# A two-layer decoder trunk on one core: the products of zeros on TensorE are taken out

## The diff under test

All four calls of `keep_warm` go, and the function with them. The order of all other instructions stays, and so do the products of zeros in `open_sums`, which open accumulations.

```diff
-            def keep_warm(n):
-
-                for _ in range(n):
-                    mm(ps[:, 7, :], zeros[:, 0:P], zeros[:], start=True, stop=True)
-
...
-                if q == 0:
-                    keep_warm(14)
                 turn_normed(q, 0)
...
             def route():
 
                 pe.wait_ge(router_lo, 1)
-                keep_warm(16)
                 for t in range(2):
                     turn_normed(3, t)
-                keep_warm(6)
                 for t in range(2):
                     pe.wait_ge(xT_lo_ready, 14 + 2 * t)
...
                 last.then_inc(logits_ps, 1)
-                keep_warm(14)
 
                 pe.wait_ge(consts_in, 16)
                 pe.wait_ge(chosen_ready, 1)
```

## The computation

```python
for layer in range(DEPTH):
    h = rmsnorm(x, mix_norm_w[layer])
    x = x + hybrid_mixer(h, w_in[layer], ...)          # three branches, gates, w_out
    h = rmsnorm(x, ffn_norm_w[layer])
    if layer % 2 == 0:
        x = x + swiglu(h, w_gate, w_up, w_down)        # 1024 -> 3584 -> 1024
    else:
        x = x + moe_swiglu(h, w_router, w_gate, w_up, w_down)
return rmsnorm(x, final_norm_w)

def moe_swiglu(h, w_router, w_gate, w_up, w_down):
    logits = h @ w_router                               # 256 x 8
    top_v, top_i = lax.top_k(logits, 2)
    top_p = jax.nn.softmax(top_v, axis=-1)
    combine = jnp.sum(one_hot(top_i, 8) * top_p[..., None], axis=-2)
    out = 0
    for e in range(8):
        out = out + combine[..., e:e + 1] * swiglu(h, w_gate[e], w_up[e], w_down[e])
    return out
```

## The kernel as it stood

| | before |
|---|---|
| median of 3 runs | 1764.81 us |
| the profiled execution's own time | 1766.32 us |
| its span | 1764.4 us |
| TensorE busy | 1742.9 us (99%), 8325 products |
| VectorE busy | 1355.2 us (77%) |
| ScalarE busy | 1110.0 us (63%) |
| chain that ended last | 98% TensorE |
| mean granted TensorE clock | 0.992 of full |
| all 50 products of zeros | 379 to 634 ns each, median 536 |

### Profiler output for the unedited kernel

One profiled execution on the slowest core, in us unless ns is written; L12 is line 12 of the kernel. 1 busy time (PEld: TensorE's weight loads), 2 busy tenths in 40 slices (PEclk: granted clock), 3 DMA queues, 4 the chain that ended last, 5 costly groups with the idle time before them and its releaser, 6 DMA issues.

```text
span 1764.4 us, 24179 instructions
## 1 busy us (share of the span) xinstructions
PE 1742.9 (99%) x8325; PEld 1445.1 (82%) x8325; DVE 1355.2 (77%) x1398; ACT 1110.0 (63%) x1268; POOL 4.6 (0%) x11
## 2 busy tenths in 40 slices
PE   9999999999999999999999999999999999999996
PEld 6898888888888988878888888888888888888885
DVE  7665565454477655679899899999898999898986
ACT  4654454444446544457777777777777777777774
POOL 0000000000000000000000000000000000000000
PEclk9999999999999999989999999999999999999998
DMA  9544546555554445849999989999899999999980
GB/s 355 171 164 144 191 167 204 189 190 190 191 176 170 158 153 191 309 159 363 373 359 369 376 305 388 371 351 373 308 383 372 360 364 373 327 366 377 355 312 37
DMA packets 207351, 486.86 MB, mean 276 GB/s; under 512 B 8588, under 2 KB 8884, under 8 KB 207284
## 3 DMA queue, kind: packets, MB, share of 16 engines
q1 hardware_dynamic: 206564, 483.41, 76.2%
q10 hardware_dynamic: 720, 2.62, 0.4%
HBM read 484.96 MB, written 1.05 MB: 275 GB/s over the span
## 4 chain that ended last, share of the span: by engine, by line
PE 98%; DVE 1%; DMA 0%; ACT 0%; issue 0%; SPq 0%; DVEq 0%
PE ps L562 29%; PE ps L557 28%; PE ps L558 28%; PE ps L628 3%; PE ps L611 1%; PE ps L620 1%; PE ps L613 1%; PE ps L680 1%; PE ps L676 1%; PE ps L959 0%; PE ps L1017 0%; PE ps L960 0%; DMA raw<-in_w_in_dram 0%; PE ps L1018 0%; PE ps L633 0%; PE ps L816 0%
## 5 line engine op out<-in xcount | busy, mean ns | idle before, releaser
L408 DVE TENSOR_TENSOR w_lo<-raw,w_hi 128x1024 fp32r<-128x1024 f32 x580 | 678.3, 1219 | 183.2 <-ACT w_hi L401 181.3
L401 ACT ACTIVATE w_hi<-raw 128x1024 fp32r<-128x1024 f32 x578 | 576.7, 1055 | 255.0 <-PE ps L562 248.5
L408 DVE TENSOR_TENSOR w_lo<-deep,w_hi 128x1024 fp32r<-128x1024 f32 x336 | 391.8, 1219 | 43.8 <-ACT w_hi L401 43.5
L401 ACT ACTIVATE w_hi<-deep 128x1024 fp32r<-128x1024 f32 x336 | 334.3, 1054 | 76.5 <-PE ps L562 76.4
L557 PE MATMUL ps<-w_hi,ex_hi 128*128 128x512 f32 x896 | 355.3, 397 | 0.0
L558 PE MATMUL ps<-w_hi,ex_lo 128*128 128x512 f32 x896 | 349.3, 390 | 0.0
L562 PE MATMUL ps<-w_lo,ex_hi 128*128 128x512 f32 x896 | 276.3, 390 | 0.0
L557 PE MATMUL ps<-w_hi,xT_hi 128*128 128x512 f32 x624 | 245.2, 393 | 0.0
L558 PE MATMUL ps<-w_hi,xT_lo 128*128 128x512 f32 x624 | 243.0, 389 | 0.0
L562 PEld LDWEIGHTS ps<-w_lo,ex_hi 128*128 128x128 f32 x896 | 168.2, 188 | 36.0
L557 PEld LDWEIGHTS ps<-w_hi,ex_hi 128*128 128x128 f32 x896 | 168.3, 188 | 34.3
(11 more groups left out here) (235 smaller groups left out, 1515.5 us busy)
## 6 DMA issues: line engine op xcount, KB each, us to landing
deep<-in_moe_w_gate_dram SPq DMA_DIRECT2D x64, 1024.0 KB, 6.6
raw<-in_moe_w_down_dram SPq DMA_DIRECT2D x64, 1024.0 KB, 6.3
raw<-in_w_in_dram SPq DMA_DIRECT2D x60, 1024.0 KB, 5.1
deep<-in_moe_w_up_dram SPq DMA_DIRECT2D x56, 1024.0 KB, 7.0
raw<-in_moe_w_up_dram SPq DMA_DIRECT2D x56, 1024.0 KB, 7.3
raw<-in_moe_w_gate_dram SPq DMA_DIRECT2D x48, 1024.0 KB, 6.8
deep<-in_moe_w_down_dram SPq DMA_DIRECT2D x48, 1024.0 KB, 6.1
raw<-in_dense_w_gate_dram SPq DMA_DIRECT2D x14, 1024.0 KB, 5.0
```

Source lines behind the costliest of these rows:

```text
L401: nc.scalar.activation(w_hi[:, j % SPLIT, part], unit[:, part], ACT.Copy).then_inc(hi_ready, 1)
L408: nc.vector.tensor_tensor(w_lo[:, j % SPLIT, part], source(j)[0][:, part], w_hi[:, j % SPLIT, part].bitcast(F32), ALU.subtract).then_inc(l ...
```

## Expected

The prediction took TensorE, busy for 99% of the span, to bound the kernel. Its terms, 0.3 - 3.4 + 3.3 + 0.6 = 0.8 us, gave 1765.6 us, between 1763.0 and 1768.0.

## Measured

The edit hardly moved the run time (+0.16%).

| | before | after |
|---|---|---|
| median of 20 runs | 1763.70 us | 1766.56 us |
| lowest and highest run | 1761.51 to 1766.68 | 1765.21 to 1767.09 |
| ratio, 95% interval | | 1.0016 (1.0009 to 1.0022) |
| the profiled execution's own time | 1766.32 us | 1766.61 us |
| its span | 1764.4 us | 1764.7 us |

The change costs 0.16%, by the ratio 2.8 us (1.6 to 3.9). TensorE issues 50 products fewer, is busy for 11.6 us less, and the kernel is slower.

The account below looks back on a forecast made before the run.

Parts of the forecast that it names:

- TensorE bounds the kernel: Whole kernel: TensorE is busy for 99% of the span, and the chain that ended last is 98% TensorE.
- what is lost at the routing carries through: Behind the start and the routing: TensorE is full at 2.4 GHz again, so nothing multiplies.
- slower first transposes and 0.3 us lost: Start: eight transposes at 1.2 GHz take about 2 us in place of 1.25, partly hidden; 0.3 us lost.
- the clock falls near 751.5 us and all logits run at half clock: Routing: TensorE idle from about 748.1, clock falls near 751.5; transposes lose 0.9 us, logits 2.4 net, together 3.3.
- The gather loses 0.6 us more: Gather: now starts at the slow clock and loses another 0.2 to 1.3 us, taken as 0.6.
- The 14 products behind the logits block the counting by 2.5 us: Behind the logits: the 14 end 2.9 us too late, of which VectorE's softmax steps would leave 2.5 to gain.
- the last seven logit products were slow anyway: Logits: the last seven of 32 products already ran slow before, so the half clock costs 2.4 us net.
- the 3.4 us of the sum: Routing: time freed by removal, from the 6 products ahead of the logits (about 0.9 us) and the 14 behind (2.5).
- its 2.4: Logits: net loss in us when the 32 products stand 0.215 us apart at 1.2 GHz, against 0.11 at 2.4.
- The sum was 0.8 us: Whole kernel: 0.3 lost at the start, 3.4 freed, 3.3 given back at the routing, 0.6 lost in the gather.
- the 0.2% that it named: Whole kernel: no change beyond 0.2%; chances 0.04 faster, 0.89 the same, 0.07 slower.
- The way named to a slower time: Low clock about 5 us longer at the start, 3 us longer into the first expert: 4 us more, about 1769.6; slower 0.07.

## Afterwards

### Why the time came out where it did, and what the prediction missed

The main cause: without the products of zeros ahead of the logits, TensorE pauses for 4.23 us between the transposes of the two token tiles in the routing. In the profile after, the granted clock falls to 0.50 (1.2 GHz) in that pause, and the second transposes, all 32 logit products, the counting and most of the gather run at half clock. (In two of the kernels with the same pause, one without the 36 products of the routing and one without the 22 ahead of the logits, it fell 1.5 to 1.8 us later, at the end of the second transposes, and the logits ran at half clock all the same.) With only those 22 products removed the kernel was 2.5 us slower (0.9 to 4.1), with only the 14 of the start -0.4 us (-1.9 to 1.2), with only the 14 behind the logits 0 us (-1.8 to 1.6); the whole change costs 2.8 us (1.6 to 3.9). With all of them removed but 16 products put into the pause, the time was that of the kernel before (ratio 0.9995, 0.9986 to 1.0004). In that kernel's profile the clock still fell 1.5 us into the logits, so the filled pause put the fall off and did not prevent it.

Point by point:

- TensorE bounds the kernel, and what is lost at the routing carries through: held. In two profiles with the same instructions from the routing on (the kernel before, and the one without the 14 products of the start), the low-part products of the experts ran from 773.1 to 1734.4 us and from 770.7 to 1731.9 us: the lead of 2.4 us is still there at their end (2.5 us).
- At the start, slower first transposes and 0.3 us lost: the transposes were slower (1.94 us in place of 1.25), but the loss was hidden, 0.02 us at the first weight products.
- In the routing the clock falls near 751.5 us and all logits run at half clock: held in the profile after, at about 751.7 us and 0.214 us apart. The time of the fall isn't fixed, as said above; but in all three profiles with the empty pause and nothing between it and the logits, these ran at half clock.
- The gather loses 0.6 us more: it took 6.5 us, against 5.5 in the profile before, so 1.0.
- The 14 products behind the logits block the counting by 2.5 us, and the last seven logit products were slow anyway: this is the step that failed. Both numbers are right for the one profiled execution before, in which the clock fell at 757.4 us. They don't hold for every execution. In the profile of the kernel without the 14 products of the start, whose routing has the same instructions, the clock stayed at 1.00 there, the logits were done at 758.1 and not 758.7, the 14 products took 3.0 and not 6.0 us, and the gather ended at 769.2 and not 772.3. Against that execution the changed kernel lost 2.8 us by the end of the logits and is 3.2 us behind at the experts' first low-part products (773.9 against 770.7). Removing the 14 alone gained nothing in the median (0 us, -1.8 to 1.6). So in such an execution less was freed than the 3.4 us of the sum, and more was lost on the logits than its 2.4. How many runs of the kernel before are of this kind was not profiled.
- The sum was 0.8 us and the measured difference 2.8. Between the two profiled executions the end of the gather moved from 772.26 to 773.11, 0.85 us; that this is so near 0.8 is in part luck, as the 0.3 us of the start did not come and the gather lost 0.4 us more. The sum described one execution of the kernel before that took 1766.32 us, where its 20 runs had the median 1763.70, and a change to how the clock behaves has to be priced against all its runs. The single runs bear this out: of 33 further runs of the kernel before, taken with the experiments, the 11 with a mean granted clock of 0.996 took 1761.36 to 1763.32 us and the 3 with 0.992, the value of the profiled one, 1765.79 to 1766.59. All 20 runs of the changed kernel have 0.991 to 0.993.
- The predicted 1765.6 us, range 1763.0 to 1768.0, held the measured 1766.56, and the change stayed below the 0.2% that it named, at 0.16%. In part that is luck: the median before came out 1.1 us lower with 20 runs (1763.70) than with 3 (1764.81), which offset part of the missed difference. The way named to a slower time, a low clock lasting longer behind the start and into the experts, was not seen: in the profile after the clock was back at about 14.2 us at the start and at about 772.2 us in the gather, ahead of the first expert's products.
- A part that nobody priced: the last eight products of the kernel, behind a pause of 2.52 us, took 3.5 us in the profile before, 3.2 in the profile after, and 2.1 with only the 14 products of the start removed and with the filled pause, by where the clock fell. Only one execution of each kernel was profiled, so how much of the 2.8 us arises there, and not in the routing, stays open.

The Trainium skill, "TensorE: Matmul & The Clock Gate", section "What's actually happening", warns that the number of products at the low clock is "run-variable". The traces agree: the same routing had its logits partly at 0.50 in one execution and wholly at 1.00 in another. With this applied to the kernel before, the sum would have had a second case, with logits wholly fast and 14 quick products behind them.

### What to carry to other kernels

Here products of zeros paid where TensorE would otherwise pause ahead of work that sets the pace, so look for the pause and price what comes behind it; at the kernel's start and behind the logits no worth was measured (-0.4 and 0 us without them). Where a change acts through the clock, one profile is one draw: compare its own time with the spread of the runs before taking "was already slow" or "was in the way" from it. Filler set right into the pause did with 16 products what 50 did before. The pause of 2.52 us ahead of the last eight products was not tried.

### What the runs showed of the hardware

The clock of one and the same kernel differs from run to run: 33 runs of the kernel before had mean granted clocks of 0.992 to 0.996, and their times, 1761.36 to 1766.59 us, went with them. Where it falls was seen in one execution of each kernel: with the same routing at about 757.4 us, within the logits, in one, and at about 763.6 us, behind them, in another. The runs of the changed kernel spread over 1.9 us only.

The logit products, with 8 or 16 columns each, did not always hold the clock, though TensorE was busy in every stretch: in the kernel with the filled pause it fell to 0.50 about 1.5 us after they began and in the kernel before about 3 us after, but not at all during them without the 14 products of the start or without the 14 behind the logits.

At the very start the granted clock column reads 1.00 although the products are slow. This stretch of the kernel before holds the 14 products of zeros, which start 0.43 us apart there, against 0.22 us in the pause of the routing at the same 1.00:

```profile
0.00:7.00 7.00, 5.64 (x14) 1.92 (x14) 0.18 (x2) 2.84 (x5) 0.81 (x7) 1.00 0.66 202
```

The profile after shows the same: 1.00 for the whole start, with the first eight transposes in 1.94 us, where 1.04 is full clock. So at the start of these traces the pace of the products tells the clock and the column doesn't.
